# Transposes of attention outputs and of token groups moved from TensorE to DMA, with the tiles and the weight placement that go with it

**Trace summary.** The page is one execution under the profiler, slowest core; times in us unless marked ns, Lnnn a source line. Parts: engine busy times, 40 slices in busy tenths (PEclk is TensorE's granted clock), DMA queues, the critical chain, the costliest instruction groups (busy, mean ns, idle before and its releaser), DMA issues.

```text
span 829.6 us, 20607 instructions; the slowest of 8 cores (825.7 to 829.6 us)
## 1 busy us (share of the span) xinstructions
PE 758.0 (91%) x7056; PEld 404.2 (49%) x7056; DVE 545.1 (66%) x1204; ACT 595.5 (72%) x781; POOL 275.8 (33%) x261
## 2 busy tenths in 40 slices
PE   0277899999999999999999999999999999999895
PEld 0233344545555555555555554545555555555452
DVE  0226587688877867667466788777778767546343
ACT  2113658766878787889899756778778797989970
POOL 9008124523650245211123445503651145111000
PEclk9999999999999999999999999999999999999997
DMA  8999914541203112231101313231203011120212
GB/s 176 174 200 176 132 52 86 119 153 53 78 27 128 27 50 80 75 106 53 53 26 45 110 31 114 87 128 53 77 27 103 27 53 53 30 74 27 78 41 113
DMA packets 24486, 68.33 MB, mean 82 GB/s; under 512 B 2241, under 2 KB 8513, under 8 KB 24386
## 3 DMA queue, kind: packets, MB, share of 16 engines
q1 hardware_dynamic: 14402, 51.55, 18.4%
q0 software_dynamic: 9984, 15.47, 12.8%
HBM read 65.70 MB, written 16.78 MB: 99 GB/s over the span
## 4 chain that ended last, share of the span: by engine, by line
PE 81%; DMA 6%; ACT 4%; DVE 3%; issue 3%; POOL 2%; another core or an unknown queue 0%; DVEq 0%; ACTq 0%; SPq 0%; POOLq 0%
PE W L367 24%; PE W L507 13%; PE W L392 11%; PE OB L487 9%; PE S L460 8%; DMA WI<-w_in 5%; PE S L466 4%; PE W L411 3%; ACT PT L595 2%; PE W L403 2%; PE W L359 2%; PE W L416 2%; PE W L422 1%; PE W L398 1%; PE W L496 1%
## 5 line engine op out<-in xcount | busy, mean ns | idle before, releaser
L367 PE MATMUL W<-HT,WI 128*128 128x512 bf16 x1024 | 240.6, 381 | 8.3 <-DMA WI<-w_in 6.3
L595 ACT ACTIVATE PT<-S 128x1024 bf16<-128x1024 f32 x224 | 222.5, 1023 | 29.1 <-PE S L466 19.1
L868 POOL TENSOR_TENSOR PT<-PT,CB 128x512 bf16<-128x512 bf16 x64 | 80.7, 1262 | 305.3 <-ACT PT L591 305.3
L856 POOL TENSOR_TENSOR RSC<-SM 128x8 bf16<-128x8 f32 x64 | 114.6, 1792 | 117.1 <-DVE SM L661 116.9
L367 PEld LDWEIGHTS W<-HT,WI 128*128 128x128 bf16 x1024 | 94.7, 98 | 114.3 <-issue 16.2
L487 PEld LDWEIGHTS OB<-KV,PT 128*128 128x128 bf16 x2176 | 90.4, 97 | 54.4 <-issue 31.4
L487 PE MATMUL OB<-KV,PT 128*128 128x65 bf16 x2176 | 108.5, 193 | 6.3 <-ACT PT L595 2.7
L392 PE MATMUL W<-WI,HT 128*128 128x512 bf16 x480 | 113.0, 379 | 0.2 <-ACT KV L536 0.2
L460 PE MATMUL S<-QR,KV 64*128 64x256 bf16 (+1 forms) x1152 | 101.0, 266 | 3.3 <-ACT PT L595 3.3
L656 DVE COPY TMP<-W 128x512 f32<-128x512 f32 x64 | 44.0, 689 | 43.1 <-ACT SQ L530 37.3
L507 PE MATMUL W<-WO,YL 128*128 128x512 bf16 x256 | 67.4, 387 | 1.5 <-ACT YA L582 1.3
(11 more groups left out here) (113 smaller groups left out, 1059.9 us busy)
## 6 DMA issues: line engine op xcount, KB each, us to landing
X<-x SPq DMA_DIRECT2D x63, 512.0 KB, 3.9
out<-X SPq DMA_DIRECT2D x32, 512.0 KB, 2.7
WI<-w_in POOLq DMA_DIRECT2D x5, 1024.0 KB, 58.0
KV<-w_ada POOLq DMA_DIRECT2D x8, 512.0 KB, 24.4
WO<-w_ada POOLq DMA_DIRECT2D x8, 256.0 KB, 78.7
WO<-w_out POOLq DMA_DIRECT2D x1, 2048.0 KB, 17.7
WI<-w_in POOLq DMA_DIRECT2D x8, 128.0 KB, 34.3
PT<-x SPq DMA_DIRECT2D x1, 512.0 KB, 23.3
```

The lines of the kernel that those rows point to most:

```text
L367: o = e.matmul(wb(st)[:, :], WI[:, kt, ft * 128:(ft + 1) * 128], HT[:, kt, :], start=(kt == 0), stop=(kt == 7))
L595: e.activation(PT[:, g % 2, :], S[g % 2][:, :], AF.Exp).then_inc(a_ex.sem, a_ex.tick(g))
L856: e.tensor_tensor(RSC[:, c:c + 8], sm(S_SSQS + c, S_SSQS + c + 8), bcast(sm(S_NHALF), [[0, 8]]), ALU.pow).then_inc(g_rsc.sem, g_rsc.tick(( ...
L868: e.tensor_tensor(p, p, bcast(TRI, [[0, 2], [0, 2], [1, 128]]), ALU.mult).then_inc(g_tri.sem, g_tri.tick(H))
```

**Old kernel.**

| | before |
|---|---|
| time, median of 3 runs | 831.42 us (830.87 to 831.68) |
| time of the profiled execution | 831.22 us |
| span of its slowest core (core 3) | 829.6 us (cores: 825.7 to 829.6) |
| TensorE matmul busy | 758.0 us, 91% |
| ScalarE busy | 595.5 us, 72% |
| VectorE busy | 545.1 us, 66% |
| GpSimd busy | 275.8 us, 33% |
| DMA, hardware queue of SyncE | 51.55 MB, 18.4% of 16 engines' span |
| chain that ended last, by engine | TensorE 81%, DMA 6%, ScalarE 4%, VectorE 3% |

**Task.**

```python
def hybrid_layer(x, c, w_ada, b_ada, norm_g, w_in, conv_w, conv_b, lru_wa, lru_ba, lru_wi, lru_bi, lru_lambda, q_norm_g, k_norm_g, w_out):
    ada = jax.nn.silu(c) @ w_ada + b_ada
    shift, scale, gate = jnp.split(ada, 3, axis=-1)
    h = rms_norm(x, norm_g) * (1.0 + scale[:, None, :]) + shift[:, None, :]
    z = h @ w_in                       # (16, 2048, 1024) @ (1024, 3072)
    xl, gl, q, k, v, ga = jnp.split(z, cuts, axis=-1)        # 512 columns each
    y_lru = rg_lru(causal_depthwise_conv(xl, conv_w, conv_b), ...) * jax.nn.silu(gl)
    q, k = rms_norm(q per head), rms_norm(k per head)        # 8 heads of 64
    # each block of 256 queries sees its own block, causally, and the 3 past blocks with the largest q.mean(k)
    y_att = moba_attention(q, k, v).reshape(B, S, D_ATTN) * jax.nn.silu(ga)
    y = jnp.concatenate([y_lru, y_att], axis=-1) @ w_out
    return x + gate[:, None, :] * y
```

**Change tried.** Token groups of tiles 2 to 7 are transposed by a DMA that SyncE issues, from HN to HT; VectorE then scales and shifts HT in place (`mo`, two steps of four 128x512 instructions a tile). Tiles 0 and 1 keep the transposes on TensorE. HT has two buffers instead of one, HN two token groups instead of four. Every head pair's output is transposed by a DMA from Y to YA, which has two buffers; the step `yt` is gone from TensorE and ScalarE. The gate's weights go into the upper parts of KV, which tiles 2 and 3 fill later, and w_out into WO without waiting for the gate. SyncE gets an order string of its own, and the strings of the other engines are new.

```diff
 def pe(e):
             elif k in ("zq", "zk", "zx", "zl"):
-                w.wait_ge(d_w, wn("tr", n, 3))
+                ht_ready(w, n, 0)
+                ht_ready(w, n, 1)
...
-                    o = e.matmul(wb(st)[:, :], WI[:, kt, ft * 128:(ft + 1) * 128], HT[:, kt, :],
+                    o = e.matmul(wb(st)[:, :], WI[:, kt, ft * 128:(ft + 1) * 128], HT[:, n % 2, kt, :],
...
-            elif k == "yt":
-                B = i
-                w.wait_ge(d_y, B * 4 + 3)
-                for hp in range(4):
-                    for qt in range(2):
-                        o = e.transpose(w16(st)[:, hp * 256 + qt * 128:hp * 256 + (qt + 1) * 128], Y[:, hp, qt, :], IDENT)
-                o.then_inc(p_w.sem, p_w.tick(wnum[st]))
             elif k == "ou":
-                w.wait_ge(a_w, wn("yt", 0, B))
                 for c in range(4):
+                    w.wait_ge(ld_y[c], B)
                     w.wait_ge(d_lru, ("yl", B // 2, c))
 def act(e):
-            elif k == "yt":
-                w.wait_ge(p_w, m)
-                w.wait_ge(p_w, wn("ou", i - 1, 3))
-                e.activation(YA[:].rearrange("p h n -> p (h n)"), w16(st)[:, :], AF.Copy).then_inc(a_w.sem, a_w.tick(m))
 def dve(e):
+            elif k == "mo":
+                w.wait_ge(d_par, "mod")
+                for u in range(4):
+                    w.wait_ge(ld_h[u], (n, u))
+                for kt in range(i * 4, i * 4 + 4):
+                    h = HT[:, n % 2, kt, :]
+                    o = e.tensor_scalar(h, h, AMOD[:, kt, n // 4:n // 4 + 1], ADAF[:, kt, n // 4:n // 4 + 1], ALU.mult, ALU.add)
+                o.then_inc(d_ht.sem, d_ht.tick((n, i)))
 def pool(e):
-        for kt in range(8):
-            e.dma_start(out=WADG[:, kt, :], in_=wada_d[kt * 128:(kt + 1) * 128, 2048:3072]) \
-                .then_inc(ld_adg.sem, ld_adg.tick(kt))
...
+            elif k == "wg":
+                w.wait_ge(p_w, wn("ada", 0, 0))
+                for half in range(2):
+                    c0 = 12352 if half else 4096
+                    e.dma_start(out=KV[:, c0:c0 + 4096].rearrange("p (k n) -> p k n", k=4),
+                                in_=wada_d[half * 512:(half + 1) * 512, 2048:3072].rearrange("(k p) n -> p k n", p=128)) \
+                        .then_inc(ld_adg.sem, ld_adg.tick(half))
+            elif k == "wo":
+                e.dma_start(out=WO[:], in_=wout_d.rearrange("(k p) n -> p k n", p=128)).then_inc(ld_wo.sem, ld_wo.tick(0))
...
-            elif k == "wo":
-                w.wait_ge(p_w, wn("gate", 0, 3))
-                e.dma_start(out=WO[:], in_=wout_d.rearrange("(k p) n -> p k n", p=128)).then_inc(ld_wo.sem, ld_wo.tick(0))
 def sp(e):
+            elif k == "ht":
+                w.wait_ge(d_hn, (n, i))
+                for z in ("zq", "zk", "zx", "zl"):
+                    w.wait_ge(p_w, wn(z, n - 2, 3))
+                for z in ("zv", "zg"):
+                    w.wait_ge(p_w, wn(z, n - 2, i))
+                e.dma_start_transpose(out=HT[:, n % 2, :, i * 128:(i + 1) * 128], in_=HN[:, i % 2, :]) \
+                    .then_inc(ld_h[i].sem, ld_h[i].tick((n, i)))
+            elif k == "yd":
+                B, hp = i // 4, i % 4
+                w.wait_ge(d_y, i)
+                w.wait_ge(p_w, wn("ou", B - 2, 3))
+                e.dma_start_transpose(out=YA[:, B % 2, hp, :].rearrange("p (a q) -> p a q", a=2),
+                                      in_=Y[:, hp, :, :].rearrange("p a q -> p (a q)")).then_inc(ld_y[hp].sem, ld_y[hp].tick(B))
```

More of the change, by code:

```diff
@@ L18 @@
 EPS = 1e-6
+NPE = 2
 NEG = -1.0e30
@@ L79 @@
 PE_ORDER = (
[L80 to L89, removed]
@@ L90 @@
-    "qrrrr")
-ACT_ORDER = (
[L92 to L98, removed]
@@ L99 @@
-DVE_ORDER = (
[L100 to L106, removed]
@@ L107 @@
-POOL_ORDER = (
-    "aaaabcbacbcbcbcbcaaedbcddabcddabcbcedbcdbcabcdbcadbcadbcdbcbcbdcabcdbcbdcbcabcddaaddbcdabcbcbdcdbcbbccdbcadddaad"
-    "ddabcdbcdbcadbcbcbacdbdcbdcaaddbbccdbbccdabcddbcabcdadbcddbcabcdbbccbcdabbdccbcadadddbcbcdbcbdcbbcdcbcbcdddddddd"
-    "dd")
+    "bbadbbddcchchchihicihcidhicoiephoeifopjfplkjekegglchggrifbboorfojdbpokbdlcchcjprhkpooilcrphfifhdijoockdhpjiglcpp"
+    "iqhooekgppqigooplcqqhppfeioocgofhjpqkqpjiloopepkoopeooqpdlcpchcphqioodphfipcpchoodphcidoohpicjpoopiicphkoophgppo"
@@ new lines @@
+    "oieioolppmfpepjooqpnqkloopqqooppffgopgpgoopjeppooepocclpookphcpdpioomdppjooqhfphooncpplcioopqpkoophqpphooqpipooi"
+    "ccfoopphhdijppoocpoopdlphoopiijoppiokpmoolpgpooqpqnppooqkppooepepoogpoopqppoogppooqoopgpqpofppoofpoopjoopqppolmp"
+    "koopeppooeoopqppojpnoopklopcpoopfhpoopgpoopgpooipfooppggpoopepojpoopcolppcoopkhcpoohpfippojoophfilpoopckpqqphqoo"
+    "coppjoophqlpiookpcpdhpdieiodjicdhoepeiopkoolqocqhpdcpcffhhooppjiqqpkcdphooiicdhpioolgcipejcphqhqlkpooidqippqooff"
+    "ggpeoojcghppjoolkepqdicepkoopqoophqlppcqpichoochfoopphidicpjoohpiclooppcokpfhooiphcjippohepookdipfidmooppfgqqlpq"
@@ new lines @@
+    "pneooeppoogpoojpgpooepkqooppdpoogpcppoomljpohfpoopqncckphpooidpooilhpocpchpoopiqhpoopqpqpoocpfiooipjhpoopcdhpkoo"
+    "pcpoopijhpoolpiekpiooplgpoompdppooqqnpfqpooeppoofpoopjopopqpooplkpopopoopgooppepoompoppoopjopqpokpoopqnlppooqppo"
+    "ogoopqpepopopopooppoopopopoppopoopgpoopoppopooppoopqooppqpoopoppopooppqpqqqqq")
+ACT_ORDER = (
+    "aaaaccbcbbbababcmbdmdemgeighdjhdfjfibkffeaamemgcmhjcibbabgmhjibkememcgabhcmgfibmamdjfhmjfmmibkaedmbmfegmhjgmmidm"
+    "mhdajmcbimbbkmcembbmmcabcmmbgmmbhmmfmmdimmejdgmmlahmmjikameemfmffmmdmgmadmbbimhmbcmmcjgmmemlabmibmmhmmjmmkbmmbea"
+    "mmcgmmbmmcimmgmmhmimjfmmalmmhmmjdmmdfmmammfmmkmfmmemmmmgmemmimmhdmmjmdmmgmlmmihbmmjmmefmmfmmkmmemffmmdgmmambbimm"
+    "hbmmjmegmmemimbhjkmmbmagmmimmhbcacdmcgjbcmaddmhmjibkcbbmmeeagmmhjbcmmbcmifbamdgbihmmcjkeemfafmdgmbfmgihadmjcmbdm"
+    "mhmjmibkbmmbemmacbgmmbimmbmhejmbgmmadhmcjemckfemmialmmddmmfmmgfmdmhmmcmfmbmimmgmejlbmbhmmcmmibmbmmjmmkmbmemmgmbm"
+    "chmmbmmgmimdhmimfmmjmcmjlkmmedmmemmmgmmmmmmmihfmmdmmmmmgjmmhmmjmmlimmkmmmmmmmdmfmmmmmmmfmmmmmmmmmmmmmmmm")
@@ new lines @@
+DVE_ORDER = (
+    "bbccbbaddccddfgfgfghfghjjfghhfgibbhhfgciilhlissmjcmlslkknngfokkuhpddbubqccmddopnfqjfgsfbmjughscfungihopgqhompfjb"
+    "gqchskmfhgjtbslcjkshtkinnftgtooplphbfqksgqmctthmseleltbsjcfigffnghtsgonohfgfjpgihbfqgshifmhhcgfsgpqkhhlsrlmtbtic"
+    "stitinjbcopkqkkseejlnmblffogspqfhcrtggsmifbchftsgtgjthjhnopffggnsqhibopfmcgqshhhmrksnttbtnclsletkkesibtijktoopqs"
+    "mtrpqsljltmfsjjgkckhnsnoopkqklmbffnsgpfqgcjihgmhifsttitogpfqbjgmcthnnofgphbqcjlhshmfgeslhlebtsftgsicfsfopggqsmhb"
+    "ttnifjgjhshfgcohpkhfqslmjfgbgttnshchtntopopkbqkclqsfmgkeeblthsmfiinltgstcnfthgfsgfoghpqjbhfjmghsofpfqgcghsfmhigi"
+    "lihjbshijcrkttnnbtscollpqkemkseloitpqskfrgmtsfgfjjhihingsffghnttgtsiofphhgqmofgpsqfhgmhlhskjrtjtinosltpqmsnoptsk"
+    "qlrmsttnntstlsookkspqpqsttstttttt")
@@ L113, in rows @@
+POOL_ORDER = (
+    "aaaaffbcbcbcbcbcbcedabcaddbcaaddbcabcbcdbcabcdbdacdbcabcddabcdbcbcbcdbacbcedbcbcddaadadbcdbcabdcbcbcdbbaccdbcdad"
+    "dadddbcddabcbcdbbccadbcabcdbcdddabcdbadbccbcbdcdbcabcdadbcadbdcbcbcbdcbacdbcbcdbcadadddbcbcdbcdbbccdbcbcbcdddddd"
+    "dddd")
+SP_ORDER = (
+    "faaaaaccceaebcfabcdabedecccbaccccacddabbeecadebccbadeacdebbcaccdabecccdbacecdecddcceaabbedcaccdbbaceccdcaecfcdeb"
+    "aceccbbabdaecdeadbeccccadbaeccbbdedeccccdeccddcceedccedceccdccedeccdedd")
 def rows():
@@ L125, in rows @@
     qk = [("qk", H, g) for H in range(64) for g in range(G0[H], G0[H + 1])]
-    yt = [("yt", 0, B) for B in range(16)]
     ou = [("ou", B, x) for B in range(16) for x in range(4)]
-    pe = [ada, row("tr"), zqk, row("zv"), row("zg"), row("zx"), row("zl"), ss, bc, row("cv"), row("gr"), row("gi"), sel,
-          mt, qk, [("pv", H, g) for k, H, g in qk], yt, ou, gate]
+    tr = row("tr", us[:NPE * 4])
+    pe = [ada, tr, zqk, row("zv"), row("zg"), row("zx"), row("zl"), ss, bc, row("cv"), row("gr"), row("gi"), sel,
+          mt, qk, [("pv", H, g) for k, H, g in qk], ou, gate]
     act = [row("xl"), zqk, row("zv"), row("zg"), row("zx"), row("zl"), row("cv"), row("gr"), row("gi"), row("gx"),
-           [("sq", n, p) for n in range(NT) for p in range(2)], mt, yt, qk]
-    dve = [ada, row("xl"), row("xn"), row("tr"), zqk, ss, bc, [("km", n, i) for n, i in q_ if i >= 4], row("zx"), row("zl"),
+           [("sq", n, p) for n in range(NT) for p in range(2)], mt, qk]
+    dve = [ada, row("xl"), row("xn"), tr, [("mo", n, p) for n in range(NPE, NT) for p in range(2)], zqk, ss, bc, [("km", n, i) for n, i in q_ if i >= 4], row("zx"), row("zl"),
            row("zg"), row("cv"), row("gi"), row("s1"), row("s2"), row("s3"), sel,
            [("fin", 0, H) for H in range(64)], ou, gate]
-    pool = [row("xl"), ss, row("rx", q_), [("tri", H, G0[H + 1] - 1) for H in range(64)], [("ones", 0, 0), ("wo", 0, 0)]]
-    return pe, act, dve, pool
+    pool = [row("xl"), ss, row("rx", q_), [("tri", H, G0[H + 1] - 1) for H in range(64)], [("ones", 0, 0), ("ones", 0, 1)], [("wg", 0, 0), ("wo", 0, 0)]]
```

(113 more changed lines are left out.)

36 lines of the change are left out of this document (1 added, 35 removed).

**Estimate beforehand.** The prediction took TensorE's matmul queue to bound the kernel: 831.4 us less 18 for the transposing steps, plus 4 for the last block and new small waits, about 817 us, 8 times in 10 between 807 and 833.

**Outcome.** Faster: a run takes 1.3% less time than it did.

The changed kernel took 821.1 us (median of three executions) against 831.42 us; the ratio is 0.9869, 95% interval 0.984 to 0.9897, or 10.9 us less (8.6 to 13.3). The profiled execution took 819.73 us, the span of its slowest core (core 7) 818.2 us.

What follows compares the result with a forecast made beforehand.

Steps and rivals of the forecast that it cites:

- What bounds the kernel: Mid-kernel: TensorE's matmul queue is the limit, busy 98.42 and 99.52 us in two stretches of 100 us.
- What is removed: TensorE's queue: 40 transposing steps of 0.45 us leave, 24 in six tiles and 16 in blocks, saving 18 us.
- ScalarE's 16 copies: ScalarE loses 16 copies of 1.03 us, 16.4 us, which matters only near the end, where attention waits for it.
- VectorE's rescaling: VectorE's rescaling reads from SBUF instead of PSUM; it was not the limit, and no saving was counted.
- The last block: At the end, only this block must wait for its transposing DMA: 0.45 + 1.03 us become perhaps 3.5, plus 2 us.
- New small waits: Small waits that the change adds, place not named: some 2 us more.
- the new placement of the weights: Of the weights, only w_out's earlier load was mentioned: it hides nothing that TensorE waited for; no time was given.
- The strongest case against: Every block's output product waits for its transposes: 38 us against 18 saved, about 851 us; chance of a slower kernel 0.15.
- the landing time of the DMA: SyncE's queue: the transposing DMAs' cost was not shown; a 512 KB load there lands in 3.9 us.
- the two HT buffers: Token groups: the second HT buffer gives their transposes a whole tile of slack, so they need not wait.
- the other terms: The additions to the sum, 4 us: 2 us at the last block and some 2 us of new small waits.

**Why the prediction was right, and which of its terms were mis-sized.**

The main cause of the 10.9 us is the time that TensorE's matmul queue no longer spends on 40 steps of eight transposes. With only those steps put back, into a kernel otherwise left as changed and with nobody waiting for them, it took 836.9 us, 14.2 us (11.5 to 16.9) more than the changed kernel by the ratios, and 0.4% or 3.3 us more than the kernel before. So the rest of the change costs 3.3 us, and the steps' 14.2 us less these are the 10.9.

- What bounds the kernel: the prediction said TensorE's queue, from 98 to 99.5 us of busy time in 100. It is so, and stays so after the change (98.02 us between 200 and 300, 98.61 between 600 and 700).
- What is removed: 40 steps of 0.45 us were put at 18 us of the span. TensorE's busy time fell by 17.3 us, but put back alone the steps were worth 14.2 us. With only the 24 of the token groups put back the kernel took 832.4 us, so these are worth 10.0 us (0.42 each), nearly in full, and the 16 of the attention outputs 4.2 us (2.5 to 5.9) instead of 7.2. This is the mis-sized term: a step's length was taken as time saved everywhere. The traces show two reasons, both at the last block. There a step put back lies in a wait for a DMA and is free (0.45 us), and with it there the last output product ran at TensorE's higher clock, in 7.07 us, where without it most cores took 8.75 us, part of it at 1.2 GHz. Without this effect of the clock, seen in one profiled execution of each kernel, the steps would be worth about 16 us and the rest of the change would cost about 5.
- ScalarE's 16 copies, 16.4 us, were said to matter only near the end. With 16 copies put back on ScalarE (591.3 us busy instead of 578.0) the kernel took 0.5 us more, within the uncertainty of 2.7 us. No gain from them can be seen. VectorE's rescaling was said not to be the limit, and its busy time fell, from 545.1 to 532.1 us.
- The last block was given 2 us for its DMA. The transpose landed in 2.30 us instead of the 3.5 us that were guessed, and the stretch from the last probability product to the output product grew from 3.6 to 4.0 us, by 0.4 us. The output product itself went from 9.94 to 8.77 us on the slowest core, as less of it ran at the lower clock, so the last block cost nothing in all.
- New small waits were given 2 us. The rest of the change, the last block, the new order and ScalarE's relief taken together, costs 3.3 us (2.0 to 4.7). TensorE's idle time grew by 5.9 us in all: 2.5 in the first 100 us, 2.6 between 100 and 700 us (9.0 to 11.5) and 2.0 between 700 and 790 (4.9 to 6.9), less 1.2 after that. At the start the waits for w_ada grew from 10.6 to 16.1 us, while those for w_in, 6.3 us before, went away; the prediction gave the new placement of the weights no price. In the middle the waits are of less than a microsecond, for GpSimd, ScalarE and VectorE. Which part of the change makes them was not tried one by one, since all engines' orders were rewritten with it.
- The strongest case against, that every block waits for its transposes (851 us), did not come about: TensorE has one wait for a transposing DMA in the whole kernel, 2.3 us at the last block. The margin is thin, though. With every transpose issued twice, the second after the first had landed, the kernel took 73 us more, from causes that were not separated; with SyncE merely waiting for each one to land, 20 us more; with an extra, unused transpose ahead of each, 17 us more. The prediction counted the landing time of the DMA, and left out that SyncE issues transposes, loads of x and stores of the output in one order, so that whatever holds that queue delays all of them. No wait for a token group's transpose shows in the changed kernel, which has the two HT buffers that the prediction counted on; no run tried it with one.

So the forecast of 817 us had the mechanism right, and the kernel became faster, by 1.3%, as the prediction held for likely (0.80). Its sum was about 3 us too low, because 18 us should have been 14.2 and the other terms cost 3.3 instead of 4. That the other terms came out so close is in part luck: the last block was given 2 us and cost none, and the waits elsewhere, given 2 us, cost more.

**What to carry to other kernels.**

Work taken off a full engine was worth nearly its start-to-start time here where that engine had nothing else to wait for (0.42 of 0.45 us), and nothing inside a wait. Putting the bare work back, without any dependence, prices it and the rest of the change with it; look then whether the clock behind the waits is the same in both traces. When work moves to DMA, look not only at the time to landing but at the issuing queue: how long each issue holds it, what stands behind in its order, and how much slack it has. Here that slack was there, and making SyncE wait for every transpose to land used it up.

**What the runs showed of the hardware that was not expected.**

- A transposing DMA holds SyncE's queue for 1.16 us (64 KB) or 1.27 us (256 KB), median; a plain 512 KB load of x holds it for 0.34 us. The lines of the tiles HT and X after (min/median/max in ns):

```profile
L921 SPq DMA_TRANSPOSE HT<-HN x24: 1217/1272/2951, 138.1 to 621.6; - x24
...
L939 SPq DMA_DIRECT2D X<-x x32: 327/338/1382, 124.2 to 807.9; - x32
```

- Transposed bytes cost the DMA engines more than plain ones. SyncE's queue went from 51.55 MB in 18.4% of 16 engines' span to 62.05 MB in 28.0%: 28.0% of 818.2 us less 18.4% of 829.6 us are 76 us for 10.5 MB, 7.3 us a MB, against 3.0 us a MB before (153 us for 51.55 MB). With an extra transpose ahead of each, which adds nothing but transposes, the queue moved 72.28 MB in 33.6% of 16 engines' 838.2 us: 53 us more than in the changed kernel for 10.2 MB, 5.1 us a MB. The packets grew from 14402 to 58178, so one of those added holds 240 bytes. The Trainium skill, "Advanced Engine Details and Errata", section "X-Bar Transpose (TRN2)", says that transposing DMAs are as fast as regular ones; these traces, with 5.1 to 7.3 us a MB against 3.0, do not agree for pieces of 64 and 256 KB within SBUF beside loads and stores of x and the output, and the measurement decides. The queue's line with the extra transposes (packets, MB, share of 16 engines' span):

```profile
q1 hardware_dynamic: 100898, 72.28, 33.6%
```

- Waiting cost more than the wait. With SyncE held behind each transpose, TensorE's idle time rose from 77.5 to 90.6 us, and its busy time for the same instructions rose too, from 740.7 to 749.1 us. Behind a wait of 3.6 us its granted clock was 0.73 for the next 10 us, though it was busy throughout, where the changed kernel had 1.00 from 100 to 700 us.
- The clock behind the last block's wait was not the same on every core. After some 2.25 us of waiting the output product took 8.75 us on six cores of the changed kernel and 7.07 us on two; with eight transposes put ahead of the wait, which was then 1.81 us, it took 7.07 us on all eight.
